# Twenty dense second-side keys in place of sixteen, and thirty-two picks summed by VectorE, in a fused decoder block

### What is the reference?

```python
s1 = jnp.einsum('bshc,kc->bshk', q[..., 0, :], peer_k1).astype(jnp.float32)
s2 = jnp.einsum('bshc,kc->bshk', q[..., 1, :], peer_k2).astype(jnp.float32)
v1, i1 = lax.top_k(s1, PEER_TOPK)
v2, i2 = lax.top_k(s2, PEER_TOPK)
comb = (v1[..., :, None] + v2[..., None, :]).reshape(B, S, PEER_HEADS, PEER_TOPK * PEER_TOPK)
vals, flat = lax.top_k(comb, PEER_TOPK)
e = (jnp.take_along_axis(i1, flat // PEER_TOPK, axis=-1) * PEER_N_KEYS
     + jnp.take_along_axis(i2, flat % PEER_TOPK, axis=-1))
g = jax.nn.softmax(vals, axis=-1).astype(h.dtype)
...
hid = jnp.einsum('td,tkd->tk', xc, peer_u[ec])
act = jax.nn.gelu(hid, approximate=False) * gc
return jnp.einsum('tk,tkd->td', act, peer_v[ec])
```

### Which lines change?

Twenty hot keys are held where there were 16. The weights of the four further keys lie in the buffer of the turned queries (`hot_more`), as the first place has room for 16. The hot rows enter the ring before picks 88, 88, 90, 92, ... up to 122, in place of 88, 90, ... up to 118. Picks 80 to 111 (heads 5 and 6) are summed by VectorE in place of 80 to 95, and folded in behind pick 115 in place of 99. Three keys in place of two are gathered whole. The one-hot columns are built for 16 tokens at a time, in eight steps, in place of 32 in four.

```diff
-HOT = 16
+HOT, HOT_FIRST = 20, 16
...
-HOT_FROM, HOT_PAIRS = 88, 17
+HOT_FROM, HOT_PAIRS = 88, 18
 HOT_BEFORE = tuple(HOT_FROM + 2 * (HOT_PAIRS * c // HOT) for c in range(HOT))
...
-BATCH, GROUP = 4, 32
+BATCH, GROUP = 4, 16
...
-WHOLE = 2
-SUMMED_HEAD, SUM_LAG, FOLD_AT = 5, 2, 99
+WHOLE = 3
+SUMMED_HEADS, SUM_LAG, FOLD_AT = range(5, 7), 2, 115
...
-SUMMED = range(SUMMED_HEAD * TOPK, (SUMMED_HEAD + 1) * TOPK)
+SUMMED = range(SUMMED_HEADS[0] * TOPK, (SUMMED_HEADS[-1] + 1) * TOPK)
...
+        hot_more = peer_qT[:, :, :, :].rearrange("p b a t -> p (b a) t")
+        hot_of = lambda c: hot_w[:, c, :] if c < HOT_FIRST else hot_more[:, c - HOT_FIRST, :]
...
-                copy(hot_w[:, :, ts].rearrange("p c (q s) -> p q s c", s=BATCH),
-                     bank(g % 2).rearrange("p (q s c) -> p q s c", s=BATCH, c=STRIP)[:, :, :, 0:HOT]).then_inc(hot_shared, 1)
+                turned = bank(g % 2).rearrange("p (q s c) -> p q s c", s=BATCH, c=STRIP)
+                copy(hot_more[:, :, ts].rearrange("p c (q s) -> p q s c", s=BATCH), turned[:, :, :, HOT_FIRST:HOT])
+                copy(hot_w[:, :, ts].rearrange("p c (q s) -> p q s c", s=BATCH), turned[:, :, :, 0:HOT_FIRST]).then_inc(hot_shared, 1)
...
                 if c == HOT:
-                    pe.wait_ge(summed, TOPK)
+                    pe.wait_ge(summed, len(SUMMED))
...
-                        last = mm(bank(6 + half), hot_w[:, c, :], slots[TURN[HOT_ROWS, c] % RING][:, D + half * NB:D + (half + 1) * NB], start=False, stop=False)
+                        last = mm(bank(6 + half), hot_of(c), slots[TURN[HOT_ROWS, c] % RING][:, D + half * NB:D + (half + 1) * NB], start=False, stop=False)
...
-                if h == SUMMED_HEAD:
+                if h in SUMMED_HEADS:
...
-                chain.link(V.tensor_reduce(hot_used[:, :], hot_w[:, :, :], AX.X, ALU.max, apply_absolute_value=True))
+                V.tensor_reduce(hot_used[:, HOT_FIRST:HOT], hot_more[:, :, :], AX.X, ALU.max, apply_absolute_value=True)
+                chain.link(V.tensor_reduce(hot_used[:, 0:HOT_FIRST], hot_w[:, :, :], AX.X, ALU.max, apply_absolute_value=True))
...
-                V.tensor_tensor(hot_w[:, c, :], hot_w[:, c, :], hot_act[:, c % 2, :], ALU.mult).then_inc(hot_w_ready, 1)
+                V.tensor_tensor(hot_of(c), hot_of(c), hot_act[:, c % 2, :], ALU.mult).then_inc(hot_w_ready, 1)
```

More of the change, by code:

```diff
@@ L215, in build @@
         slots = [ada_slot[3], early[:, 3 * SLOT:4 * SLOT], out_slot[3], *in_slot, spare[:, :], out_slot[0], *ada_slot[0:2], *out_slot[1:3], ada_slot[2]]
[L216 to L221, removed]
+        hot_w = early[:, 0:HOT_FIRST * P].rearrange("p (c t) -> p c t", c=HOT_FIRST)
+        uT = early[:, HOT_FIRST * P:HOT_FIRST * P + 2 * D].rearrange("p (b j e) -> p b j e", b=2, j=DC)
+        one_at, row_at = HOT_FIRST * P, HOT_FIRST * P + 2 * GROUP * HOT
+        one_col = early[:, one_at:row_at].rearrange("p (b t c) -> p b t c", b=2, t=GROUP)
+        ln2 = early[:, HOT_FIRST * P + 2 * D:HOT_FIRST * P + 4 * D].rearrange("p (a n) -> p a n", a=2)
+        one_row = early[:, row_at:row_at + ROW_BUFS * BATCH * P].rearrange("p (b t e) -> p b t e", b=ROW_BUFS, t=BATCH)
         h2_other = early[:, 3 * SLOT - D:3 * SLOT]
```

### What does the profiler show before the change?

How to read it: one execution, slowest core, us unless ns; L and a number is a source line. 1 busy time by engine, 2 the same in 40 slices (tenths; PEclk the granted TensorE clock), 3 DMA queues, 4 the chain that set the end, 5 groups by cost and what they waited for, 6 DMA issues and landing times.

```text
span 530.3 us, 6915 instructions; the slowest of 8 cores (511.3 to 530.3 us)
## 1 busy us (share of the span) xinstructions
PE 386.7 (73%) x2269; PEld 207.2 (39%) x2269; DVE 375.7 (71%) x1106; ACT 177.3 (33%) x522; POOL 203.0 (38%) x178
## 2 busy tenths in 40 slices
PE   3449989989996999553655477666238689989872
PEld 1346555438993332110111123222135355545531
DVE  4752778633966999999989899998755634334467
ACT  1100271003117126342531835553222333344430
POOL 8910000000433656734526156556314353545601
PEclk9999999876887888766758579998568999999997
DMA  8999999999797999999999999999998999999961
GB/s 250 332 322 345 343 327 339 344 343 340 237 310 261 305 331 346 338 346 337 308 341 343 326 343 316 334 343 336 342 319 298 311 323 324 315 336 300 360 230 40
DMA packets 29412, 166.84 MB, mean 315 GB/s; under 512 B 8589, under 2 KB 9101, under 8 KB 10091
## 3 DMA queue, kind: packets, MB, share of 16 engines
q0 software_dynamic: 20976, 121.15, 68.0%
q1 hardware_dynamic: 7056, 45.04, 25.1%
q10 hardware_dynamic: 1344, 0.20, 0.2%
HBM read 195.73 MB, written 0.52 MB: 370 GB/s over the span
## 4 chain that ended last, share of the span: by engine, by line
PE 35%; DMA 32%; DVE 17%; issue 8%; ACT 5%; POOL 2%; POOLq 0%; SPq 0%; DVEq 0%; ACTq 0%
DMA w_in_then_mix_then_wpq<-in_uv_dram,expert_u 23%; PE ps L851 7%; PE ps L820 7%; DMA w_ada_pieces<-in_w_ada_dram 5%; PE ps L720 4%; DMA early<-in_uv_dram,expert_u 3%; PE ps L951 3%; DVE early L1292 3%; PE ps L778 3%; DVE w_in_then_mix_then_wpq L1251 2%; PE ps L683 2%; PE ps L940 2%; DVE w_out_then_wpq L1251 2%; DVE w_ada_pieces L1251 2%; POOL w_in_then_mix_then_wpq L459 1%
## 5 line engine op out<-in xcount | busy, mean ns | idle before, releaser
L566 ACT ACTIVATE act_u<-hid 128x1 f32<-128x1 f32 x128 | 25.6, 200 | 161.8 <-DVE w_in_then_mix_then_wpq L1251 51.1
L459 POOL DMA_INDIRECT w_ada_pieces<-in_uv_dram,expert_u x33 | 40.6, 1230 | 87.7 <-DVE expert_u L1188 33.4
L851 PE MATMUL ps<-w_ada_pieces,diag 64*64 64x512 f32 x216 | 52.0, 746 | 23.8 <-ACT diag L473 23.8
L851 PE MATMUL ps<-w_in_then_mix_then_wpq,diag 64*64 64x512 f32 x344 | 54.2, 671 | 17.7 <-ACT diag L473 17.7
L459 POOL DMA_INDIRECT w_in_then_mix_then_wpq<-in_uv_dram,expert_u x47 | 56.1, 1193 | 23.4 <-PE ps L851 11.4
L851 PE MATMUL ps<-w_out_then_wpq,diag 64*64 64x512 f32 x200 | 49.9, 703 | 19.8 <-ACT diag L473 19.8
L459 POOL DMA_INDIRECT w_out_then_wpq<-in_uv_dram,expert_u x31 | 38.8, 1252 | 34.9 <-PE ps L851 17.1
L1251 DVE SCALAR_TENSOR_TENSOR w_in_then_mix_then_wpq<-w_in_then_mix_then_wpq,score 128x1024 f32<-128x1024 f32 x22 | 26.8, 1225 | 33.3 <-DMA w_in_then_mix_then_wpq<-in_uv_dram,expert_u 33.3
L1043 DVE SCALAR_TENSOR_TENSOR early<-w_ada_pieces,c_act,early 128x1024 f32<-128x1024 f32 x29 | 37.5, 1294 | 4.9 <-DMA w_ada_pieces<-in_w_ada_dram 4.1
L473 ACT ACTIVATE weight<-act_u,gates 128x1 f32<-128x1 f32 x128 | 37.7, 295 | 4.2
L885 PEld LDWEIGHTS ps<-h2T,early 128*128 128x128 f32 x256 | 33.1, 203 | 14.9 <-issue 7.7
(11 more groups left out here) (270 smaller groups left out, 823.5 us busy)
## 6 DMA issues: line engine op xcount, KB each, us to landing
w_ada_pieces<-in_w_ada_dram SPq DMA_DIRECT2D x20, 1024.0 KB, 11.5
w_in_then_mix_then_wpq<-in_w_pq_dram SPq DMA_DIRECT2D x5, 1024.0 KB, 14.7
w_out_then_wpq<-in_w_out_dram SPq DMA_DIRECT2D x2, 2048.0 KB, 30.3
w_in_then_mix_then_wpq<-in_w_qkv_dram SPq DMA_DIRECT2D x4, 768.0 KB, 17.8
w_ada_pieces<-in_w_pq_dram SPq DMA_DIRECT2D x3, 1024.0 KB, 21.0
w_out_then_wpq<-in_w_ada_dram SPq DMA_DIRECT2D x3, 1024.0 KB, 25.7
w_in_then_mix_then_wpq<-in_w_pin_dram SPq DMA_DIRECT2D x1, 2048.0 KB, 26.2
early<-in_xT_dram SPq DMA_DIRECT2D x1, 1024.0 KB, 13.6
```

The source lines that it names most:

```text
L459: pool.indirect_dma_start(slots[slot], None, d["uv"], bass.IndirectOffsetOnAxis(ap=expert_u[:, k:k + 1], axis=0), bounds_check=KEYS * KEYS ...
L566: nc.scalar.activation(act_u[:, k:k + 1], hid[:, k:k + 1], ACT.Gelu).then_inc(gelu_done, 1)
L851: last = mm(bank(4 + 2 * c + half)[home, :], tile_diag[rows_r, (k + c) % 8, :], slot[rows_r, D + half * NB:D + (half + 1) * NB], start=(k ...
```

### What were the times without the change?

| | before |
|---|---|
| median of three runs | 527.59 us (527.4 to 541.54) |
| the profiled execution, its own time | 532.11 us |
| its span on the slowest core (core 5) | 530.3 us |
| spans of the eight cores | 511.3 to 530.3 us |
| TensorE matmul busy | 386.7 us (73%) |
| VectorE busy | 375.7 us (71%) |
| ScalarE busy | 177.3 us (33%) |
| GpSimd busy | 203.0 us (38%) |
| DMA, mean over the span | 315 GB/s, 166.84 MB |
| chain that ended last | TensorE 35%, DMA 32%, VectorE 17% |

### Faster or slower?

The kernel now needs 1.4% more time.

| | before | after |
|---|---|---|
| median | 527.5 us (526.82 to 541.54) | 535.59 us (533.46 to 555.35) |
| ratio to before, 95% interval | | 1.0144 [1.0104, 1.0185] |
| profiled execution, its own time | 532.11 us | 533.46 us |
| its span on the slowest core | 530.3 us (core 5) | 531.6 us (core 1) |
| median span of the eight cores | 519.9 us | 526.0 us |

The account below looks back on a forecast made before the run. VectorE and DMA were taken as full up to about 350 us, then the gathers' bytes as setting the end, TensorE close behind. 8 us gained, less 1 to 2 us: 527.6 - 6.6 = 521 us, between 512 and 530.

Parts of the forecast that it names:

- The bytes: Gathers of the whole kernel: 5.9 MB of pick rows out, 3.1 MB of key rows in, net 2.8 MB less.
- the early 12 us of DMA time: Before the hot rows start: about 12 us of DMA time go, shortening the backlog that the late, DMA-bound part begins with.
- the net of the bytes: Gathers over the whole kernel: 2.8 MB less at 335 GB/s, a gain of 8 us.
- the TensorE term: Four keys at about 5 us each less eight pairs at 2.1 us: net plus 5 us of TensorE work.
- the sixteen sums: VectorE: sixteen more sums of about 1.2 us each fit into its waits for DMA.
- The extra comparisons and tables: VectorE's full stretch, up to about 350 us: wider comparisons and split column tables add some 3 us.
- The rival: Behind pick 111 TensorE becomes the limit, holds hot rows' ring slots, starves the gathers: 533 us; no separate chance given.

### Why was the prediction wrong?

The main cause of the 8 us: the four added keys bring their TensorE work and their rows into the last 50 us, behind pick 112, where TensorE and the DMA engines both had little left; there they cost 11.5 us. The bytes that they save lie mostly in front, where VectorE sets the pace, and all the rest of the change gives back only some 4 us. Shown by taking both away for the four keys (one transpose and one product of eight, an eighth of the output's width, no rows): the time goes from 1.014 to 0.992 of the kernel before, 11.5 us less than the changed kernel and 4 us less than before. The picks tell where: from pick 112 to 127 the kernel before took 44.1 us with three keys entering the ring there (41.4 us with the sixteen further sums alone added), the changed one 48.6 us with five, and the one without both 39.6 us with one left. The four keys cost 9.0 us there. A further 1.3 us is the end behind pick 127 (15.8 us, 14.5 before, 14.7 without both), where the last key's output now stands.

- **The bytes were right.** The prediction had 2.8 MB less net; the software queue moved 2.25 MB less in the mean of the cores. Counted over the reference's picks, 659 picks per core fall out, 428 of them ahead of pick 88, and 384 rows of keys come in.
- **The step that failed first: that the early 12 us of DMA time would shorten the backlog, and that the net of the bytes is gained.** The 428 rows are 3.5 MB, 10 us at 335 GB/s, yet VectorE reached pick 88 at 374.4 us in place of 374.0. From 170 to 320 us VectorE had 138.45 us of work in 150 (139.15 before), and core 1's DMA engines went from 332 to 314 GB/s. With 15 ring slots the gathers can't run further ahead than VectorE and TensorE free slots, so time saved on the transfers became idle time. Some came through, 3.7 us at pick 96, and was used up by pick 112 (461.6 us, 461.3 before), by which two keys more had entered the ring. With the added keys' rows and work taken away, the whole saving is worth 4 us.
- **The step that failed most: the TensorE term, net plus 5 us and 1 to 2 us of time.** The prices held: a key costs 1.9 + 1.8 + 1.04 us, about 5; a pair 1.95 (2.1 forecast). Four keys at 5 less eight pairs at 2.1 are 3 us and not 5, a slip that doesn't matter here. What was wrong is that they were netted over the whole. The eight pairs went away at picks 96 to 111; the sums alone, with the old keys, gave 0.9993 [0.9964, 1.0022], so that work had been free. From pick 112 on there are five keys in place of three, two more at 4.8 us, and no pair fewer; the matmul that folds the sums in came there too (1.7 us, behind pick 115 in place of 99), which cost nothing in the kernel with the sums alone. TensorE then runs in rounds of 6.81 us with 0.29 us idle, as the kernel before did at its fastest, and the last gathers' issues wait for it. About 1.15 us of each round is ScalarE's, between a key's products and the next pair: a last round without transposes still took 6.81 us. With the four keys' gathers empty the round stayed at 6.81 us and picks 112 to 127 at 48.4 us (48.6 in the changed kernel, 44.1 before).
- **Why no single removal told it.** Without TensorE's work for the four keys picks 112 to 127 still took 46.1 us, with the DMA engines at 0.99; without their rows 48.4 us, with TensorE at 28.44 of 30 us; without both 39.6 us. Halving six pairs' matmuls brought 1.6 us by the ratios and an earlier place for two keys that fall together 1.3 us, both within the intervals. The exact share of each, and how much is the last key's later place (before pick 122, not 118), stays open: with the last key at 118 picks 112 to 127 took 40.2 us, but the denser start cost 9.8 us ahead of them, with core 5's DMA engines at 0.71. That run and those with one removal were in a slower group of runs (536.5 us for the kernel before), without the changed kernel beside them, and the trace without the rows is of an execution 6.7 us above its median. By its ratio, 1.0058, that kernel gained more than its picks 112 to 127 show.
- **VectorE.** That the sixteen sums fit into its waits for rows was right (0.9993 with them alone). Keys without the further sums took 539.39 and 540.41 us in the two comparable executions, so the sums seem even to have saved 4 to 5 us of the keys' cost. The extra comparisons and tables, some 3 us in the forecast, show as 2.4 us: picks 48 to 80 took 87.1 us in place of 84.7 (84.7 also with the sums alone, 87.1 without both). Picks 80 to 88 took 1.1 us less, and pick 88 came 0.4 us later.
- **The rival was the outcome.** The prediction named TensorE as the limit behind pick 111, holding ring slots, with 533 us; 535.6 us came. The range ended at 530 us and left it out, though TensorE's 27.82 busy us of 30 stood in the rows. It had only half of it: with TensorE's work on the four keys taken away the kernel was still slower than before (1.0034), as the transfers stood close behind. The Trainium skill (Perfetto Trace Analysis, Identifying the Most-Contended Engine) says that TensorE's matmul busy share is not a good measure of how close a kernel is to roofline, and that its headroom is to be judged by the use of its peak rate (MFU) and the busy share of its weight loads. The trace agrees on the first: over the whole span of core 1 the matmul share was 71% before and 70% after, though the kernel got slower. On the second it differs: the weight loads were busy for 16.12 of 30 us from 470 us on, which looks like room, while a round left TensorE 0.29 us of 6.81; the round decided. The Trainium skill (Perfetto Trace Analysis, Optimization Strategy) also speaks of kernels with several regimes whose most-contended engine changes. The trace agrees: VectorE was busy for 29.82 of 30 us up to 350 us and for 13.00 of 30 us from 470 us on, where TensorE had 27.32.

### What carries over to other kernels?

Work and bytes must be netted stage by stage: what is taken out where another engine sets the pace is worth little (16 us of transfers gave 4), and what is put into a stage where two engines stand at over 90% costs time at once (9.0 us for four keys from pick 112 on). Add up one round of the last stage on each engine, and along the waits between them, before trading one resource for another; here it was 6.81 us through TensorE and ScalarE, and the place of the last keys decides how many such rounds lie in the last stage. If one removal gives back little, remove both suspects together before dropping either.

### What did the runs show of the hardware?

- A float32 round on TensorE at a granted clock of 1.00 came out the same to 0.01 us, 6.81 us, in the kernel before, the changed one and the one without the added keys' rows. On core 1 of the changed kernel the DMA engines were at 0.97 in the round from 493 us and at 0.83 in the next; that difference in load made none to the matmuls.
- TensorE's granted clock behind 500 us was 1.00 in the kernel without the added keys' rows (14.21 us busy of 15) and 0.73 in the one without their TensorE work (8.01 of 15). There it was 0.50, the level of 1.2 GHz, from 505 to 508 us, behind 5.17 us without a matmul, and a matmul record of a pair took 1.06 us in place of 0.60. In the kernel without both it was 0.97 with 8.84 of 15 us busy, so the busy time of a window alone doesn't tell the clock.
- The kernel before took 525 to 527.5 us in three groups of runs and 536.5 us in a fourth, a larger difference than the one under study. In that group its mean granted clock over all cores was 0.865, against 0.89 in two of the others. In the group's three traces pick 48 came 6 to 9 us later than in the changed kernel's; from there on the picks up to 88 took as long (103 us). Why is not shown: the group bears the same chip number (12) as one at 527 us. Only ratios to the kernel before, from the same group, can be set beside each other, and even those with care.
